# A two-block transformer on one core: opening, adaLN columns, x renewal and cross attention reordered

### What is the reference?

```python
for l in range(2):                                    # first block
    h = rmsnorm(x, g_mix_pre[l]);  mix = three attentions on h @ w_in[l]
    x = x + rmsnorm(mix @ w_out[l], g_mix_post[l])
    x = x + rmsnorm(cross_attention(rmsnorm(x, g_x_pre[l]), rmsnorm(mem, g_x_mem[l]), w_xq, w_xkv, w_xo), g_x_post[l])
    x = x + rmsnorm(swiglu(rmsnorm(x, g_ffn_pre[l])), g_ffn_post[l])

def cross_attention(h, mem_n, w_q, w_kv, w_o):        # 4 heads of 256
    s = einsum('bqhd,bmhd->bhqm', q, k) / sqrt(256);  p = softmax(s)
    return einsum('bhqm,bmhd->bqhd', p, v).reshape(B, S, 1024) @ w_o

for i in range(2):                                    # second block
    m = silu(c) @ ada_w[i] + ada_b[i]                 # 9 rows of 1024: shift, scale, gate; the same for c_ctx
    x = layer_norm(ALPHA * x + 0.5 * gate * swiglu(x * (1 + scale) + shift), g, b)
    ...                                               # attention or convolution, then a second half-step
```

### Which lines change?

The opening issues the constants' and the memory's loads later, zeroes only part of the landing ring, makes the first low halves of the weights on VectorE, and runs three matmuls on a filled tile at the start. The angle, memory-norm and distance tables are made earlier among the first products. `ada_columns` reads the turned rows straight from PSUM and makes the folds there in the same step. `renew` becomes `new_x_rows`, which goes through two PSUM banks and comes behind the first eviction of the next group. Cross attention turns query pairs inside the second group of products and between scores, and each head's output as it is done; the last is turned behind the first unit of the next product.

```diff
-            pool.memset(land[:, :, :], 0.0).then_inc(*my.up("zeroed"))
+            pool.memset(land[:, :, 2 * IN_GW:UW], 0.0).then_inc(*my.up("zeroed"))
+            for s in ("units", "hi_ready", "lo_ready"):
+                my.n[s] = RING
...
+                if now:                                   # make_h on ScalarE
+                    split(1)
+                    high(0)
+                    high(1)
+                    split(RING - 1)
+                    load_constants()
+                    high(2)
+                    high(3)
+                    return
...
+            def first_low(u):                             # VectorE
+                dve.wait_ge(sems["hi_ready"], my.next("hi_ready"))
+                dve.tensor_tensor(w_lo[:, u, :], land[:, u, :], w_hi[:, u, :].bitcast(F32), ALU.subtract).then_inc(*my.up("lo_ready"))
...
             def products_in(l):                           # VectorE
                 dve.wait_ge(*my.last())
+                if l == 0:
+                    angles()
+                    memory_rstd()
+                    dve.wait_ge(*my.last())
                 scaled_out("zin", 0, IN_GW, 0, R_X, "taken")
                 if l == 0:
-                    angles()
+                    tables()
+                    distances()
                 scaled_out("zin", 1, IN_GW, 1, R_X, "taken")
...
-                    step(dve.tensor_tensor(x[:, t, :], z[:, t, :], rows[:, 1, :], ALU.mult))
-                    dve.tensor_tensor(x[:, t, :], x[:, t, :], rows[:, 2, :], ALU.add).then_inc(*my.up("x_new"))
+                    step(dve.tensor_tensor(two_banks(OUT), z[:, t, :], rows[:, 1, :], ALU.mult))
+                    dve.tensor_tensor(x[:, t, :], two_banks(OUT), rows[:, 2, :], ALU.add).then_inc(*my.up("x_new"))
...
             def ada_columns(part):                        # VectorE
-                step(dve.tensor_copy(mcol[:, of, :], bank(ADA_OUT, 3 * P).rearrange("p (a b) -> p a b", a=3)[:, of, 0:72]))
+                got = bank(ADA_OUT, 3 * P).rearrange("p (a b) -> p a b", a=3)
+                step(dve.tensor_copy(mcol[:, of, :], got[:, of, 0:72]))
                 for v in (1, 4, 7):
-                    ins_ = dve.tensor_scalar(mcol[:, of, v * KC:(v + 1) * KC], mcol[:, of, v * KC:(v + 1) * KC], 1.0, None, ALU.add)
+                    ins_ = dve.tensor_scalar(mcol[:, of, v * KC:(v + 1) * KC], got[:, of, v * KC:(v + 1) * KC], 1.0, None, ALU.add)
...
-                    dve.tensor_tensor(fold[:, j, 0, :], cols[:, G_LN + at:G_LN + at + KC], scale, ALU.mult)
-                    step(dve.tensor_tensor(fold[:, j, 1, :], cols[:, B_LN + at:B_LN + at + KC], scale, ALU.mult))
-                    step(dve.tensor_tensor(fold[:, j, 1, :], fold[:, j, 1, :], shift, ALU.add))
+                    dve.scalar_tensor_tensor(fold[:, j, 0, :], scale, 1.0, cols[:, G_LN + at:G_LN + at + KC], ALU.add, ALU.mult)
+                    step(dve.scalar_tensor_tensor(fold[:, j, 1, :], scale, 1.0, cols[:, B_LN + at:B_LN + at + KC], ALU.add, ALU.mult))
+                    ins_ = dve.tensor_tensor(fold[:, j, 1, :], shift, fold[:, j, 1, :], ALU.add)
...
             def products_q(w):                            # TensorE
                 group_by_tile((0, 2), GW, fresh=True)
-                group((1, 3), GW)
+                n["taken"] += 1
+
+                def first_heads():
+                    pe.wait_ge(sems["taken"], my.at("taken", n["taken"]))
+                    turn_query(0, 0)
+                    turn_query(1, 2)
+
+                group((1, 3), GW, after={2: first_heads})
...
+                    pe.wait_ge(sems["copied"], my.at("copied", n["copied"]))     # attend, cross
+                    score(0)
+                    score(1)
...
+                        if m > WEIGH_LAG:
+                            turn_head_x(m - WEIGH_LAG - 1, o0, p0)
...
+                    at = {0: lambda: turn_head_x(KC // 2 - 1, o0, p0)}           # products_y
```

More of the change, by code:

```diff
@@ L69 @@
 PI_IN = 3.1415925
-START_LOADS = 9
+START_LOADS = 8
 R_X, R_Y, R_MEM = 8, 10, 30
@@ L120 @@
 TURN_O_BANK = (0, 2, 1, 3)
+X_TURN_BANK = (1, 3, 4, 5)
 OUT_IN = {"mixer": {9: 0, 10: 1}, "na": {17: 0}}
@@ L129, in score_bank @@
     if which == "cross":
-        return m
+        return (0, 2, 1, 3)[m]
     if which == "na" and pair >= NA_FILLED and pair % 2 == 0:
@@ L305, in build @@
             "start_in",
+            "filled",
             "landed0", "landed1", "landed2", "landed3",
@@ L448, in forward @@
             do("start")
-            do("make_h", "x", gain=G_MIX)
+            do("make_h", "x", gain=G_MIX, now=True)
             for l in range(DEPTH):
@@ L487, in forward @@
             for i in range(DEPTH):
-                do("ffn_in", f"ffn_w_in_2{i}0", ada=i == 0, aside=i == 0)
+                do("ffn_in", f"ffn_w_in_2{i}0", ada=i == 0, aside=i == 0, renewed=i > 0)
                 ln_rows(i, 0, 2, 0)
@@ L507, in forward @@
                 do("renew")
-                do("ffn_in", f"ffn_w_in_2{i}1")
+                do("ffn_in", f"ffn_w_in_2{i}1", renewed=True)
                 ln_rows(i, 0, 8, 2)
@@ L682, in products_y, with ffn_in @@
                 stream(w, 0, 8, extra, rolled=False)
-            def ffn_in(w, rms=False, ada=False, aside=False):
+            def ffn_in(w, rms=False, ada=False, aside=False, renewed=False):
                 if not ada:
@@ L903, in split, with load_constants, load @@
                     unit()
[L905 to L909, removed]
+            def load_constants():
+                def load(dst, src, name="start_in"):
+                    act.dma_start(dst, src).then_inc(sems[name], 16)
                 load(pos_i[:, :], bass.AP(ins["positions"].tensor, 0, [(0, P), (1, SEQ)]))
@@ L914, in start @@
                      bass.AP(ins["diff_lambda"].tensor, 0, [(0, P), (1, DEPTH * 4 * DIFF_D)]))
+                load(ccol[:, :, :], ins["ccol"])
                 load(band[:, :, :], ins["band"])
@@ L919, in start @@
                      bass.AP(ins["diff_head_g"].tensor, 0, [(0, P), (1, DEPTH * DIFF_V)]))
-                split(RING)
+                load(io[:, :, :], ins["mem"][0].rearrange("(t p) d -> p t d", p=P), "io_in")
             def tables():
+                act.wait_ge(sems["squares"], my.at("squares", n["squares"]))
+                act.wait_ge(sems["io_in"], 16)
                 for t in range(T):
                     act.activation(z[:, t, :], io[:, t, :], ACT.Square, accum_out=stat[:, 28 + t:29 + t]).then_inc(*my.up("squares"))
+                act.wait_ge(sems["start_in"], my.next("start_in", 16 * START_LOADS))
                 act.activation(csig[:, :, :], ccol[:, :, :], ACT.Exp, scale=-1.0).then_inc(*my.up("start_act"))
@@ L953, in products_in @@
             def products_in(l):
-                split(2 * RING)
                 if l == 0:
-                    act.wait_ge(sems["start_in"], my.next("start_in", 16 * START_LOADS))
+                    split(RING - 1)
+                    tables()
+                    split(RING + 1)
                 else:
+                    split(2 * RING)
                     act.wait_ge(sems["ada_steps"], ada_steps_of(10 * l))
@@ L966, in products_in @@
                 n["split_lo"] += KC // 2
-                if l == 0:
-                    tables()
-                split(RING)
+                split(RING + 2)
                 n["w_used"] += 16
@@ L977, in products_in @@
                                           accum_out=stat[:, 18 + t:19 + t]).then_inc(*my.up("mla_sq"))
-                split(RING)
+                split(RING - 2)
             def products_na():
@@ L995, in products_q, with copy_turned @@
             def products_q(w):
-                split(8)
+                split(7)
+                copy_turned(0, 0)
+                copy_turned(1, 2)
+                split(1)
                 n["w_used"] += 8
                 n["taken"] += 2
+            def copy_turned(kp, b):
+                act.wait_ge(sems["turned"], my.next("turned"))
+                act.activation(flat(qT_x[:, 2 * kp:2 * kp + 2, :]), bank(b), ACT.Copy).then_inc(*my.up("copied"))
             def products_y(w, keys=False, ada_load=False, sums=0, done=0, conv=False):
@@ L1118, in halves, with make_h @@
                 return affine, high
-            def make_h(src, gain=None, mod=None, folded=None):
+            def make_h(src, gain=None, mod=None, folded=None, now=False):
                 affine, high = halves(src, gain, mod, folded)
+                if now:
+                    split(1)
+                    high(0)
+                    high(1)
+                    split(RING - 1)
+                    load_constants()
+                    high(2)
+                    high(3)
+                    return
                 for i in range(4):
@@ L1212, in last_ln, with o_hi @@
                 act.activation(z[:, 0, :], two_banks(0), ACT.Identity, scale=stat[:, 8:9], bias=stat[:, 12:13]).then_inc(*my.up("normed_v"))
[L1214 to L1220, removed]
```

(117 more changed lines are left out.)

25 lines of the change are left out of this document (11 added, 14 removed).

### What did one profiled run look like?

The page is one execution under the profiler, slowest core; times in us unless marked ns, Lnnn a source line. Parts: engine busy times, 40 slices in busy tenths (PEclk is TensorE's granted clock), DMA queues, the critical chain, the costliest instruction groups (busy, mean ns, idle before and its releaser), DMA issues.

```text
span 2279.6 us, 32283 instructions
## 1 busy us (share of the span) xinstructions
PE 2150.2 (94%) x10191; PEld 1740.0 (76%) x10191; DVE 1000.3 (44%) x1887; ACT 1070.4 (47%) x1646; POOL 1703.5 (75%) x1369
## 2 busy tenths in 40 slices
PE   6899899999998999799999998999999999899997
PEld 5687778777876787588778877887887788687886
DVE  5555667653555544553454443364113310444112
ACT  4464454445653544344354454465443544445442
POOL 6645488877453888598878879825988888687986
PEclk9999999999999999899999999999999999999999
DMA  6534387755343877487868765623656566464663
GB/s 222 153 120 147 132 293 249 278 173 162 119 137 135 282 271 260 156 278 248 322 232 293 274 232 151 200 76 102 197 181 199 162 186 211 133 213 151 194 202 120
DMA packets 135862, 447.10 MB, mean 196 GB/s; under 512 B 22538, under 2 KB 28130, under 8 KB 135768
## 3 DMA queue, kind: packets, MB, share of 16 engines
q1 hardware_dynamic: 129080, 426.62, 56.9%
q10 hardware_dynamic: 6688, 19.23, 2.4%
HBM read 444.60 MB, written 3.03 MB: 196 GB/s over the span
## 4 chain that ended last, share of the span: by engine, by line
POOL 49%; issue 29%; PE 19%; DVE 1%; POOLq 1%; DMA 0%; ACT 0%; SPq 0%; ACTq 0%; DVEq 0%
POOL w_lo L785 48%; PE ps L2086 5%; PE ps L2088 5%; PE ps L2087 5%; PE ps L2593 1%; PE ps L2558 1%; PE ps L2581 1%; PE ps L2408 1%; POOLq L186 0%; POOL ada_land L831 0%; PE ps L2554 0%; POOLq L783 0%; DMA land<-w_ffn_out_dram 0%; PE ps L2524 0%; PE ps L2323 0%
## 5 line engine op out<-in xcount | busy, mean ns | idle before, releaser
L785 POOL TENSOR_TENSOR w_lo<-land,w_hi 128x512 fp32r<-128x512 f32 x1308 | 1662.8, 1303 | 528.1 <-ACT w_hi L890 527.6
L890 ACT ACTIVATE w_hi<-land 128x1024 fp32r<-128x1024 f32 x654 | 692.4, 1060 | 954.2 <-PE ps L2088 739.4
L2086 PE MATMUL ps<-w_hi,h_hi 128*128 128x512 f32 (+1 forms) x1840 | 731.9, 398 | 61.8 <-DVE h_lo L1466 30.6
L2088 PE MATMUL ps<-w_hi,h_lo 128*128 128x512 f32 (+1 forms) x1840 | 718.4, 390 | 0.0
L2087 PE MATMUL ps<-w_lo,h_hi 128*128 128x512 f32 (+1 forms) x1840 | 717.6, 390 | 0.0
L2086 PEld LDWEIGHTS ps<-w_hi,h_hi 128*128 128x128 f32 x1840 | 346.7, 188 | 157.2 <-issue 46.6
L2088 PEld LDWEIGHTS ps<-w_hi,h_lo 128*128 128x128 f32 x1840 | 346.6, 188 | 73.6
L2087 PEld LDWEIGHTS ps<-w_lo,h_hi 128*128 128x128 f32 x1840 | 347.2, 189 | 67.0
L1489 DVE TENSOR_TENSOR hid_lo<-ps,hid_hi 128x512 f32 (+1 forms) x77 | 53.2, 691 | 570.5 <-ACT hid_hi L1032 570.5
L2086 PE MATMUL ps<-w_hi,hid_hi 128*128 128x512 f32 x616 | 245.9, 399 | 5.7 <-POOL w_lo L785 5.7
L2087 PE MATMUL ps<-w_lo,hid_hi 128*128 128x512 f32 x616 | 244.1, 396 | 0.0
(11 more groups left out here) (281 smaller groups left out, 1949.8 us busy)
## 6 DMA issues: line engine op xcount, KB each, us to landing
land<-ffn_w_in_dram SPq DMA_DIRECT2D x220, 512.0 KB, 3.6
ada_land<-ada_w_dram SPq DMA_DIRECT2D x144, 512.0 KB, 5.3
land<-ffn_w_out_dram SPq DMA_DIRECT2D x110, 512.0 KB, 4.2
land<-w_ffn_in_dram SPq DMA_DIRECT2D x88, 512.0 KB, 4.2
land<-w_ffn_out_dram SPq DMA_DIRECT2D x44, 512.0 KB, 4.3
land<-na_w_qkv_dram SPq DMA_DIRECT2D x40, 512.0 KB, 4.2
land<-w_xkv_dram SPq DMA_DIRECT2D x32, 512.0 KB, 3.6
land<-w_in_dram SPq DMA_DIRECT2D x32, 488.0 KB, 3.4
```

Of the source, the lines that this page charges most:

```text
L785: done = pool.tensor_tensor(w_lo[:, slot, half], land[:, slot, half], w_hi[:, slot, half].bitcast(F32), ALU.subtract)
L890: act.activation(w_hi[:, slot, :], land[:, slot, :], ACT.Copy).then_inc(*my.up("hi_ready"))
L2086: pe.matmul(dst, lh, wh, start=first, stop=False)
L2088: done = pe.matmul(dst, ll, wh, start=False, stop=last)
```

### What were the times without the change?

| | before |
|---|---|
| time, median of 3 (us) | 2281.34 (2280.79 to 2282.84) |
| the profiled execution's own time / its span (us) | 2281.45 / 2279.6 |
| TensorE matmul, busy | 2150.2 us, 94% |
| GpSimd, busy | 1703.5 us, 75% |
| ScalarE, busy | 1070.4 us, 47% |
| VectorE, busy | 1000.3 us, 44% |
| DMA, mean over the span | 196 GB/s |
| mean granted TensorE clock | 0.99 |

### What was expected?

TensorE was taken to bound nearly every stage, so only its idle or lowered-clock stretches counted. The terms 12 + 3.5 + 4 + 7 + 4 = 30.5 us gave 2251 us, range 2238 to 2266.

### What happened to the run time?

The edit saved 1.3% of the run time.

| | before | after |
|---|---|---|
| time, median (us) | 2281.23 (2280.79 to 2282.84, 4 runs) | 2253.53 (2248.86 to 2256.45, 4 runs) |
| ratio, with 95% interval | | 0.9868 (0.9842 to 0.9894) |
| the profiled execution's own time / its span (us) | 2281.45 / 2279.6 | 2254.71 / 2252.8 |

What follows compares the result with a forecast made beforehand.

Steps and rivals of the forecast that it cites:

- Columns and folds: adaLN low-half wait: reading PSUM shortens VectorE's chain from 13 to about 3 us, saving 12 us with the lowered clock.
- Renewal of x: Renewing x through PSUM instead of between SBUF tiles, where GpSimd's halves slow: 4 us in five places together.
- the 37.1 us that the forecast named: TensorE's total wait for GpSimd's low halves in stretches where x is renewed between SBUF tiles.
- an earlier first product: At the start, less traffic ahead of x and a first low half on VectorE bring it 3.5 us earlier.
- earlier tables: Between 70 and 78 us TensorE waits some 5 us for VectorE's tables; making them sooner gives 4 us.
- the eviction of the first group behind the angles: In the opening, sixteen microseconds of angles beside GpSimd could delay it and stall the first groups beyond the opening's win.
- Cross attention: TensorE idles about 5 us a layer, 2.1 in the output's turn; filling it gives 3.5 us twice, 7 us.
- a way to the other side: Slower case: opening stalls plus new waits in cross attention and behind evictions give 2288 us; chance of slower 0.04.

### Why the total was right, and which of its terms were not

The kernel got 27.7 us faster (2281.23 to 2253.53 us), against 30.5 us forecast. The main cause is the adaLN columns: reading them from PSUM took 13.7 us out of one stage, and with them computed from SBUF again the kernel took 2263.44 us, 9.9 more. The second is the renewal of x through PSUM: with it between SBUF tiles again the kernel took 2261.47 us, 7.9 more. Run again beside these two, the kernel before took 2283.39 us in place of 2281.23, so both differences are uncertain by some 2 us; no single time of either is as low as the changed kernel's highest (2256.45).

1. **Columns and folds, forecast 12 us, measured 13.7 in the trace.** The step was that thirteen tiny VectorE operations of 1.2 us each beside GpSimd hold up an adaLN sum for which TensorE waits 11.6 us, and that they take about 0.2 us with an operand in PSUM. They took 0.31 us and less, and the chain from the first of them to the next adaLN sum fell from 14.7 us to 1.75. TensorE's wait of 11.6 us for `ada_lo` went, and so did the half clock behind it. With the operands in SBUF again the wait was 11.3 us and the stage 14.1 us longer. That fits the section "Who interferes with whom" of the Trainium skill's page "SBUF — State Buffer": a VectorE instruction with two SBUF inputs contends with a GpSimd instruction that reads SBUF, and one with at most one SBUF input outside the two-port modes does not. The trace agrees, with 1.2 to 1.3 us against 0.15 to 0.17 for the folds.

2. **Renewal of x, forecast 4 us, measured 8.2 from the first renewal to the end.** The step was that the two operations of about 2 us a tile between SBUF tiles slow GpSimd's halves, for which TensorE waits. The mechanism was right and the forecast size was half of what came: about 2.1, 2.0, 1.3, 1.4 and 1.4 us at the five renewals. The add fell from 2.2 us to 1.22; the product, still of two SBUF tiles, took 1.75 to 2.3. GpSimd's halves took about 1.3 us each, and about 2.25 beside an operation between SBUF tiles; at one renewal two of five were slow, and four of five with both operations between SBUF tiles. TensorE's wait for low halves in these stages went from 21.1 us to 10.2 (the 37.1 us that the forecast named were of the whole span). With the renewal between SBUF tiles but behind the eviction it was 17.6, and the stages as long as before: the place gave no time, the operand did. The forecast gives no working for its 4 us, so what it left out is not known.

3. **The opening, forecast 3.5 us for an earlier first product and 4 for earlier tables, measured 5.8 together.** The first product came 6.9 us earlier, twice the forecast: turning x began at 6.6 us in place of 9.0, where it had waited for the load of `cols`, and the wait behind it for the first halves fell from 7.5 us to 3.0. At one time the work stood 8.8 us ahead. Then 7.7 us were given back. The forecast feared the eviction of the first group behind the angles; these took 7.4 us in place of 16.5, and the cause was on ScalarE, where the tables, waiting for the memory tensor and for VectorE's angles, stood ahead of the eighth unit's high half, so that TensorE waited 4.65 us and went on at half clock. With the tables put one unit later this wait was gone and the next unit started 6.6 us earlier, 2.7 to 5.6 against four other traces with the changed kernel's opening, and only then a wait of 2.1 us for that eviction showed. The time did not move (2253.02 us), so what the opening could give beyond this stays open. The stretch of the tables gave 4.7 us against 4. This opening varies: at its end four other traces of it were 7.1 to 11.0 us ahead of before, and this one 5.8.

4. **Cross attention, forecast 3.5 us in each layer, measured 3.6 lost in the first and 4.7 gained in the second.** This is the step that failed: it counted TensorE's idle time in the old order as what turning earlier would fill, took the evicted queries to be ready when the turn wants them, and put new waits at nothing in its sum, though it named them as a way to the other side. In the first layer VectorE ends an adaLN sum ahead of that eviction. Before, the sum ended behind the second group of products, which needs no eviction; now TensorE waits 4.9 us for it inside the group and runs on at half clock, and the next adaLN sum is waited for 2.5 us more. With the turn one unit later the wait fell to 2.2 us, the half clock in the group went, and the trace shows 4.6 us won in the first layer and 1.7 lost in the second against the changed kernel. Filling the idle time gave more than forecast as far as the first output product, 8.6 us in the second layer, where a stretch at half clock went with it, and 4.1 in the first with the turn one unit later. Among the output products 3 to 4 us of it were lost again: TensorE comes there earlier and waits for an adaLN sum, 2.5 us in the first layer, and in the second for such a sum and for low halves, 4.9 us in place of 2.9. With cross attention put back as it was the kernel took 2255.24 us, 1.7 us more with overlapping intervals, so the times alone do not tell the effect of this part from none.

5. **The sum.** In the two traces the stages add up to 5.9 (opening) - 3.6 + 4.7 (cross attention) + 13.7 (columns) + 8.2 (from the first renewal on) - 2.1 (between the two cross attentions) = 26.8 us, the difference of the spans. That the total came close is in part luck: cross attention gave 5.9 us less than forecast, the opening 1.6 less, and the renewal 4.2 and the columns 1.7 more. Of the 2.1 us some 1.2 went between 484 us and 488, at half clock in this trace and at full clock before; four other traces with the new cross attention gained up to 0.7 us or lost up to 1.6 between the two layers, so this term is of the size of what differs between executions.

### What carries over to other kernels?

In these traces a tiny VectorE operation between SBUF operands took about as long as one whole GpSimd operation when GpSimd streamed beside it (1.21 against 1.25 us); where a chain of such operations ends in something that TensorE waits for, leave one operand in PSUM, and count what the streaming engine gets back as well (its halves of 2.25 us were 1.3 without such an operation). Before a wait is moved earlier, look at what else the releasing engine does first: here an adaLN sum that was hidden behind a group which needs no eviction became a stall of 4.9 us inside the group. Look also at what TensorE then meets earlier than it did. An operation set into another engine's stream of weights must have its inputs there by then, or the weights wait with it, as the eighth unit did in the opening (4.65 us of TensorE).

### What did the runs show of the hardware that was not expected?

The small operations of one chain show the change of pace as GpSimd stops. In the timeline of the kernel before, in the opening, one line is run twice on the same tile, and what differs is GpSimd's low halves, which ended at 64.77 us:

```profile
55.99 8.78 POOL L785 TENSOR_TENSOR w_lo<-land,w_hi 128x512 fp32r<-128x512 f32 x7
...
62.32 1.21 DVE L1369 SCALAR_TENSOR_TENSOR newton<-newton 128x2 f32<-128x2 f32 x1
...
65.02 0.16 DVE L1369 SCALAR_TENSOR_TENSOR newton<-newton 128x2 f32<-128x2 f32 x1
```

An operation of two elements a partition took 1.21 us with GpSimd beside it, about one of its halves (8.78 / 7 = 1.25 us), and 0.16 without. In the changed kernel the same step of another reciprocal square root, on four elements a partition and with one operand in PSUM, runs beside GpSimd:

```profile
68.40 9.95 POOL L787 TENSOR_TENSOR w_lo<-land,w_hi 128x512 fp32r<-128x512 f32 x8 [8.48 <-ACT w_hi L892]
72.02 0.16 DVE L1387 SCALAR_TENSOR_TENSOR newton<-ps,newton 128x4 f32<-128x4 f32 x1
```

So neither SBUF operands nor a busy GpSimd alone made the operation slow; both together did.

The granted clock differed between traces in a stage that no edit touches. In the neighbourhood attention the trace with the query pairs turned later had a granted clock of 0.50 to 0.52, the level of 1.2 GHz, from 1470 us to 1490, where the changed kernel's had 1.00, 2.4 GHz, with TensorE busy 19.61 of the 20 us from 1440 to 1460 in both. It cost 9.7 us by the starts of the same products. What brought the clock down there is not shown. Single executions of the changed kernel lie between 2248.86 and 2256.45 us, so a difference of some 4 us, such as that of the tables or of the query pairs, needs the trace of its stage and is not read from a few times.
